# Re-ordered projection takes, x loads on another queue, and the pooling mixer's y between two blocks

**Profile.** The page is one execution under the profiler, slowest core; times in us unless marked ns, Lnnn a source line. Parts: engine busy times, 40 slices in busy tenths (PEclk is TensorE's granted clock), DMA queues, the critical chain, the costliest instruction groups (busy, mean ns, idle before and its releaser), DMA issues.

```text
span 1225.7 us, 21960 instructions; the slowest of 8 cores (1219.2 to 1225.7 us)
## 1 busy us (share of the span) xinstructions
PE 1075.9 (88%) x5888; PEld 444.5 (36%) x5888; DVE 937.4 (76%) x1208; ACT 881.6 (72%) x1215; POOL 173.1 (14%) x221
## 2 busy tenths in 40 slices
PE   4779898999878999889889889889889887998997
PEld 1324343443343343333333333333333332333443
DVE  3666776423547999999999999999999998994332
ACT  3243232347658999999999999999999998885223
POOL 2004555355400000000000000000000000001335
PEclk9989998999999999999999999999999997998999
DMA  8996667720000000000000000000000004501223
GB/s 160 240 203 165 166 162 170 161 56 10 1 23 13 17 11 18 10 10 18 10 10 18 10 10 19 10 10 19 10 10 10 1 2 69 95 1 35 78 74 116
DMA packets 67334, 68.36 MB, mean 56 GB/s; under 512 B 38672, under 2 KB 55056, under 8 KB 66320
## 3 DMA queue, kind: packets, MB, share of 16 engines
q1 hardware_dynamic: 63472, 50.35, 15.0%
q0 software_dynamic: 3312, 16.25, 8.3%
q10 hardware_dynamic: 432, 0.35, 0.1%
HBM read 66.41 MB, written 16.78 MB: 68 GB/s over the span
## 4 chain that ended last, share of the span: by engine, by line
PE 49%; ACT 19%; issue 13%; DVE 12%; DMA 4%; POOL 1%; ACTq 1%; DVEq 0%; SPq 0%; POOLq 0%
PE ps L529 8%; ACT E L839 8%; PE ps L558 6%; PE ps L483 5%; PE ps L607 5%; PE ps L624 5%; PE ps L593 4%; PE ps L649 4%; ACT spb L846 4%; PE ps L509 4%; DMA Win<-a_w_in 3%; ACT lnv L824 3%; PE ps L611 3%; DVE ab L1081 2%; PE ps L526 2%
## 5 line engine op out<-in xcount | busy, mean ns | idle before, releaser
L839 ACT ACTIVATE E<-ps 128x1024 f32<-128x1024 f32 (+1 forms) x320 | 306.6, 958 | 16.9 <-PE ps L611 12.0
L1071 DVE SCALAR_TENSOR_TENSOR E<-E,U 128x1024 f32<-128x1024 f32 (+1 forms) x160 | 178.4, 1115 | 18.6 <-ACT E L839 5.1
L846 ACT ACTIVATE spb<-E 128x1024 bf16<-128x1024 f32 (+1 forms) x160 | 159.3, 996 | 18.8 <-DVE E L1071 17.0
L607 PE MATMUL ps<-QT,KT 64*128 64x512 bf16 (+1 forms) x640 | 120.6, 368 | 42.4 <-ACT E L839 38.0
L483 PE MATMUL ps<-xh,Win 128*128 128x512 bf16 x512 | 122.5, 394 | 18.3 <-DVE xh L944 8.9
L649 PE MATMUL ps<-ab,Vt 128*64 128x512 bf16 (+1 forms) x704 | 125.7, 369 | 2.7 <-DVE ab L1081 2.1
L624 PE MATMUL ps<-spb,cstb 128*128 128x256 bf16 (+1 forms) x384 | 89.7, 329 | 35.8 <-ACT spb L846 32.3
L1065 DVE TENSOR_SCALAR U<-E 128x1024 f32<-128x1024 f32 (+1 forms) x160 | 101.0, 631 | 2.8 <-ACT E L839 2.8
L350 POOL DMA_DIRECT2D xh<-b_w_out x1 | 0.6, 567 | 696.0 <-PE ps L649 696.0
L368 POOL TENSOR_SCALAR wsb<-wst,vecs_sb 128x256 bf16<-128x256 f32 x128 | 75.0, 589 | 150.3 <-DMA wst<-w_kv 108.6
L1081 DVE SCALAR_TENSOR_TENSOR ab<-E,gb_y 128x1024 bf16<-128x1024 f32 x65 | 79.4, 1222 | 15.6 <-ACT gb_y L861 14.6
(11 more groups left out here) (100 smaller groups left out, 1762.7 us busy)
## 6 DMA issues: line engine op xcount, KB each, us to landing
wst<-w_kv SPq DMA_DIRECT2D x64, 128.0 KB, 3.2
wst<-b_w_in SPq DMA_DIRECT2D x64, 128.0 KB, 3.0
outT<-xT_sb SPq DMA_DIRECT2D x32, 256.0 KB, 2.2
xT_sb<-xT SPq DMA_DIRECT2D x3, 2048.0 KB, 16.2
Win<-a_w_in POOLq DMA_DIRECT2D x8, 512.0 KB, 20.3
xT_sb<-xT SPq DMA_DIRECT2D x4, 512.0 KB, 9.6
Wout<-a_w_out POOLq DMA_DIRECT2D x1, 2048.0 KB, 58.7
Wgate<-ple_gate_w POOLq DMA_DIRECT2D x1, 2048.0 KB, 76.4
```

The costliest lines, as they stand in the source:

```text
L607: ins = e.matmul(ps[:, h, lo:TT], KT2[c % 2][p0:p0 + 64, sk * 256 + par:sk * 256 + 256:2], QT2[c % 2][p0:p0 + 64, qt * TT + lo:(qt + 1) * ...
L839: e.activation(out=dst[:, :, lo:TT], in_=ps[:, 0:2, lo:TT], func=AF.Exp).then_inc(a_e, 1)
L846: e.activation(out=spb[n % 2][:, :, lo:TT], in_=E1[n % 2][:, :, lo:TT], func=AF.Ln).then_inc(a_sp, 1)
L1071: e.scalar_tensor_tensor(E1[n % 2][:, :, lo:TT], E1[n % 2][:, :, lo:TT], 1.0, U0[:, :, lo:TT], ALU.add, ALU.mult).then_inc(v_p, 1)
```

**Old kernel.**

| | before |
|---|---|
| time, median of 3 (us) | 1226.52 (1226.39 to 1227.66) |
| profiled execution: time / span of its slowest core (us) | 1226.75 / 1225.7 |
| TensorE, VectorE, ScalarE busy, share of the span | 88%, 76%, 72% |
| stretch 400 to 1050 us: TensorE, VectorE, ScalarE busy (us) | 576.29, 615.33, 617.93 |
| stretch 130 to 175 us (mixer): TensorE, VectorE busy (us) | 42.03, 31.06 |
| stretch 30 to 60 us: TensorE busy (us), DMA GB/s | 21.50, 243 |

**Reference program.**

```python
# layer 0 (A)
h = rms_norm(x, a_norm);  u, z = split(h @ w_in)
pooled[g] = trailing_mean(u[g], w in (2, 4, 8, 16)) - u[g]      # 4 groups of 256 channels
x = x + ((pooled @ w_group * scale) * silu(z)) @ w_out
x = x + (p[0] @ ple_w[0]) * sigmoid(x @ ple_gate_w[0])
# layer 1 (B), 16 heads of 64
k, v = split(rms_norm(x, kv_norm) @ w_kv);  k = rms_norm(k per head)
q, z = split(rms_norm(x, b_norm) @ b_w_in); q = rms_norm(q per head)
A[t, s] = beta[t, s] * prod_{s<j<t} (1 - beta[t, j]),  beta = sigmoid(q.k / 8), s < t
x = x + ((A @ v) * silu(z)) @ w_out
x = x + (p[1] @ ple_w[1]) * sigmoid(x @ ple_gate_w[1])
# x: (8, 2048, 1024)
```

**Patch.** The takes of the next pair alternate between v and the others instead of running k, q, v, z. x of tiles 1 to 3 is loaded on GpSimd's queue, tile 1 before the last two chunks of Win, tiles 2 and 3 after Wout; SyncE's queue then holds only the weight rounds, after the last chunk of Win. VectorE does the two y of a pooling group between the two pooled blocks of the next group instead of after both. In the first takes ScalarE does the roots of a take ahead of the pass of the next where a v take lies between, and the statistics matmul comes within the take that follows. The odd squares of tile 0 move from ScalarE to VectorE.

```diff
@@ -40,10 +40,18 @@
 NT = NC_ * NS
 
 
+
+
 FIRST = [('k', 0), ('k', 1), ('q', 0), ('q', 1), ('v', 0), ('v', 1), ('k', 2), ('q', 2), ('v', 2),
-         ('k', 3), ('q', 3), ('v', 3), ('z', 0), ('z', 1), ('z', 2), ('z', 3)]
-REST = [(nm, t) for nm in 'kqvz' for t in range(4)]
-TAKES = [(c, nm, t) for c in range(NC_) for nm, t in (FIRST if c == 0 else REST)]
+         ('k', 3), ('q', 3), ('v', 3)]
+REST = [('k', 0), ('v', 0), ('k', 1), ('k', 2), ('k', 3), ('v', 1), ('q', 0), ('q', 1),
+        ('q', 2), ('v', 2), ('q', 3), ('z', 0), ('z', 1), ('v', 3), ('z', 2), ('z', 3)]
+
+LOOP0 = [(0, 'z', 0), (1, 'k', 0), (1, 'v', 0), (0, 'z', 1), (1, 'k', 1), (1, 'k', 2), (1, 'v', 1), (0, 'z', 2),
+         (1, 'k', 3), (1, 'q', 0), (1, 'v', 2), (0, 'z', 3), (1, 'q', 1), (1, 'q', 2), (1, 'v', 3), (1, 'q', 3),
+         (1, 'z', 0), (1, 'z', 1), (1, 'z', 2), (1, 'z', 3)]
+N0 = len(FIRST)
+TAKES = [(0, nm, t) for nm, t in FIRST] + LOOP0 + [(c, nm, t) for c in range(2, NC_) for nm, t in REST]
 take_at = {k: i for i, k in enumerate(TAKES)}
 
 act_at, stat_at = {}, {}
@@ -54,10 +62,6 @@
         stat_at[_i] = len(stat_at)
 
 
-
-N0 = 12
-
-
 def ready(c, nm):
     return max(take_at[c, nm, t] for t in range(4)) + 1
 
@@ -72,7 +76,7 @@
 LOADS = sorted(((c, nm) for c in range(1, NC_) for nm in 'kqvz'), key=lambda s: ready(s[0] - 1, s[1]))
 
 
-G_MOVE = (NC_ - 2) * NS + 10
+G_MOVE = (NC_ - 2) * NS + 14
 
 
 OUT0 = ((0, 1), (2, 3), (4,), (5, 6, 7))
@@ -101,11 +105,13 @@
     if c == 0:
 
         return N0 + i, 0, 2 if TAKES[N0 + i][1] == 'v' else 1
-    if i < 8:
-        return take_at[c + 1, 'kq'[i // 4], i % 4], 0, 1
-    if i < 16:
-        return take_at[c + 1, 'v', (i - 8) // 2], 3 * (i % 2), 1
-    return take_at[c + 1, 'z', i - 16], 0, 1
+
+    t = N0 + NS + (c - 1) * len(REST)
+    for nm, _ in REST:
+        if i < (2 if nm == 'v' else 1):
+            return t, 3 * i, 1
+        i -= 2 if nm == 'v' else 1
+        t += 1
 
 
 def v_taken(n):
@@ -253,7 +259,7 @@
     d_wsb = [sem(f"d_wsb{i}") for i in range(RD)]
     d_wout1, d_wgate1, d_wple1, d_out = sem("d_wout1"), sem("d_wgate1"), sem("d_wple1"), sem("d_out")
     g_init = sem("g_init")
-    a_sq, p_sq = sem("a_sq"), sem("p_sq")
+    a_sq, v_sq, p_sq = sem("a_sq"), sem("v_sq"), sem("p_sq")
     a_ln, a_rstd = sem("a_ln"), sem("a_rstd")
     v_xh = sem("v_xh")
     p_uz, a_uz = sem("p_uz"), sem("a_uz")
@@ -286,11 +292,8 @@
         e = nc.sync
         for i in range(NC_ // 2):
             e.dma_start(out=xT[:, 0, 2 * i:2 * i + 2, :], in_=xT_d[0, :, 2 * i:2 * i + 2, :]).then_inc(d_x0[i], 16)
-        for tt in range(1, NTT):
-
-            e.wait_ge(d_win[2 * tt + 1], 16)
-            e.dma_start(out=xT[:, tt, :, :], in_=xT_d[tt]).then_inc(d_x[tt], 16)
-
+
+        e.wait_ge(d_win[NC_ - 1], 16)
         for r in range(len(ROUNDS) + RD):
             if r >= RD:
                 nm, cg, kc = ROUNDS[r - RD]
@@ -322,12 +325,16 @@
 
         e.wait_ge(d_x0[1], 16)
         for c in range(NC_):
+            if c == NC_ - 2:
+                pool_xload(e, 1)
             e.dma_start(out=Win[:, c, :, :, :], in_=awin_d[c]).then_inc(d_win[c], 16)
             if c == 1:
                 e.dma_start(out=Wg[:], in_=awg_d).then_inc(d_wg, 16)
 
                 e.memset(ubuf[:, :, 0:HALO], 0.0).then_inc(g_init, 1)
         e.dma_start(out=Wout0[:], in_=awout_d).then_inc(d_wout0, 16)
+        pool_xload(e, 2)
+        pool_xload(e, 3)
         e.dma_start(out=Wple0[:], in_=plew_d[0]).then_inc(d_wple0, 16)
         e.dma_start(out=Wgate0[:], in_=gate_d[0]).then_inc(d_wgate0, 16)
         e.wait_ge(d_vecs, 16)
@@ -358,6 +365,9 @@
             if tt + 2 < NTT:
                 e.wait_ge(p_ple, 64 + 16 * (tt + 1))
                 pool_pload(e, 1, tt + 2)
+
+    def pool_xload(e, tt):
+        e.dma_start(out=xT[:, tt, :, :], in_=xT_d[tt]).then_inc(d_x[tt], 16)
 
     def pool_scale(e, r):
         nm, cg, kc = ROUNDS[r]
@@ -418,11 +428,12 @@
         for t in range(N0):
             for part in range(6 if TAKES[t][1] == 'v' else 3):
                 pe_take(e, t, part)
-            if t >= 1 and t - 1 in stat_at:
-                pe_stat(e, t - 1)
-            if t < 4:
-                pe_rms(e, 2 * NTT - 1, 2 * t, 4)
-                pe_rms(e, 2 * NTT - 1, 2 * t + 1, 4)
+
+                if part == 2 and t - 1 in stat_at:
+                    pe_stat(e, t - 1)
+            if 1 <= t <= 4:
+                pe_rms(e, 2 * NTT - 1, 2 * t - 2, 4)
+                pe_rms(e, 2 * NTT - 1, 2 * t - 1, 4)
 
         e.wait_ge(v_f, N0 - 2)
         pe_qk(e, 0, 0)
@@ -465,7 +476,10 @@
         if c == 0 and k == 2 * NTT - 1:
 
             e.wait_ge(v_tm, 30)
-        e.wait_ge(a_sq, NC_ * k + c + 1)
+        if k == 0 and c % 2 == 1:
+            e.wait_ge(v_sq, c // 2 + 1)
+        else:
+            e.wait_ge(a_sq, c // 2 + 1 if k == 0 else NC_ * k + c + 1 - NC_ // 2)
         e.matmul(ps[:, bank, :], ond, sqb[c % 2][:], start=(c == 0), stop=(c == NC_ - 1)).then_inc(p_sq, 1)
 
     def pe_front(e, tt, g):
@@ -656,7 +670,7 @@
         e.dma_start(out=cstb[:], in_=cst_d).then_inc(d_cst, 16)
         e.dma_start(out=vecs[:], in_=vecs_d).then_inc(d_vecs, 16)
         e.dma_start(out=rcf[:], in_=rc_d).then_inc(d_rc, 16)
-        for c in range(NC_):
+        for c in range(0, NC_, 2):
             act_sq(e, 0, c)
         act_rstd(e, 0, 7)
         for tt in range(NTT):
@@ -685,14 +699,19 @@
 
         todo = [t for t in range(N0) if t in act_at]
         for a in range(len(todo) + 1):
+
+            gap = a >= 1 and (a == len(todo) or todo[a] > todo[a - 1] + 1)
             if a < 4:
                 act_sq(e, 2 * NTT - 1, 2 * a)
                 act_sq(e, 2 * NTT - 1, 2 * a + 1)
-            if a == 3:
+            if gap:
+                act_pass2(e, todo[a - 1])
+                act_pass3(e, todo[a - 1])
+            if a == 4:
                 act_rstd(e, 2 * NTT - 1, 4)
             if a < len(todo):
                 act_pass1(e, todo[a])
-            if a >= 1:
+            if a >= 1 and not gap:
                 act_pass2(e, todo[a - 1])
                 act_pass3(e, todo[a - 1])
         for n in range(NT + 2):
@@ -863,19 +882,26 @@
 
     def dve_program():
         e = nc.vector
+        for c in range(1, NC_, 2):
+            e.wait_ge(d_x0[c // 2], 16)
+            if c >= 2:
+                e.wait_ge(p_sq, c - 1)
+            e.tensor_tensor(sqb[1][:], xap(c, 0), xap(c, 0), ALU.mult).then_inc(v_sq, 1)
         for c in range(NC_):
             dve_xh0(e, 0, c)
         e.wait_ge(d_rc, 16)
         e.wait_ge(g_init, 1)
         nadd = 0
         for tt in range(NTT):
-            nadd = dve_front(e, tt, 0, nadd)
+            nadd = dve_front(e, tt, 0, 0, nadd)
+            nadd = dve_front(e, tt, 0, 1, nadd)
             for g in range(4):
-                if g + 1 < 4:
-                    nadd = dve_front(e, tt, g + 1, nadd)
                 if g < 3:
+
+                    nadd = dve_front(e, tt, g + 1, 0, nadd)
                     dve_y0(e, tt, 2 * g)
                     dve_y0(e, tt, 2 * g + 1)
+                    nadd = dve_front(e, tt, g + 1, 1, nadd)
                     if tt > 0:
                         for n in OUT0[g]:
                             dve_out0(e, tt - 1, n)
@@ -949,43 +975,42 @@
         e.wait_ge(g_xadd, NC_ * tt + c + 1)
         e.tensor_tensor(xh1[:, c, tt * TT:(tt + 1) * TT], xap(c, tt), rstd[NTT + tt], ALU.mult).then_inc(v_xh, 1)
 
-    def dve_front(e, tt, g, nadd):
+    def dve_front(e, tt, g, cl, nadd):
...
+        if cl == 1 and tt + 1 < NTT:
```

More of the change, by code:

```diff
@@ L950, in dve_xh1 @@
         e.tensor_tensor(xh1[:, c, tt * TT:(tt + 1) * TT], xap(c, tt), rstd[NTT + tt], ALU.mult).then_inc(v_xh, 1)
-    def dve_front(e, tt, g, nadd):
+    def dve_front(e, tt, g, cl, nadd):
         w = POOL_W[g]
         L = HALO + TT
[L955 to L972, removed]
-            e.wait_ge(v_add, nadd)
[L975 to L988, removed]
@@ new lines, in dve_front @@
+        c = 2 * g + cl
+        e.wait_ge(a_uz, 16 * tt + 2 * c + 1)
+        if tt > 0:
+            e.wait_ge(v_halo, NC_ * (tt - 1) + c + 1)
+        src = ubuf[:, c, :]
+        step, lo, bi = 1, 0, 0
+        while step < w:
+            lo2 = lo + step
+            dst = sAB[bi]
+            if step > 1:
+                e.wait_ge(v_add, nadd)
+            elif NC_ * tt + c >= 1:
+                e.wait_ge(v_pool, NC_ * tt + c)
+            e.tensor_tensor(dst[:, lo2:L], src[:, lo2:L], src[:, lo2 - step:L - step], ALU.add).then_inc(v_add, 1)
+            nadd += 1
+            src, bi, lo, step = dst[:, :], bi ^ 1, lo2, 2 * step
@@ new lines, in dve_front @@
+        e.wait_ge(v_add, nadd)
+        if tt > 0 or g >= 2:
+            t2, g2 = (tt, g - 2) if g >= 2 else (tt - 1, g + 2)
+            e.wait_ge(p_om, om_at['m', t2, 2 * g2 + 1] + 1)
+        ins = e.scalar_tensor_tensor(pooled[g % 2][:, cl, :], src[:, HALO:HALO + TT], 1.0 / w, ubuf[:, c, HALO:HALO + TT],
```

(9 more changed lines are left out.)

**After the run.** Faster: a run takes 1.2% less time than it did.

The changed kernel takes 1212.11 us (median of 4 runs, 1210.16 to 1216.15) for 1226.45 us of the kernel before beside it: a ratio of 0.988, 95% interval 0.9841 to 0.9918. It is 14.3 us faster (by the interval 10 to 20 us); the forecast was 1212.

A forecast was written before the change was run, and what follows sets the result against it. The prediction took ScalarE and VectorE to bind the attention loop, and the wait for Win the start. Its terms summed as 1226.5 - 9 - 3 - 2 - 1 = 1211.5 us; predicted 1212 us, range 1196 to 1229.

The forecast's parts named there:

- the loop: Attention loop: alternating takes let one engine's slack serve the other, a third of at most 28 us: -9 us.
- the first takes: Takes ahead of the attention loop: the roots where a v take lies between, -1 us.
- layer 0: Layer 0, the start and the pooling mixer: net -3 us and -2 us.
- the start: Start of layer 0: Win earlier, against weight rounds competing with x of tile 2; net -3 us.
- the mixer: Pooling mixer: one pooled block of about 3 us comes off before y, but PE has little idle there: -2 us.
- the estimate of 4 to 8: Start of layer 0: only x of tile 1 stays ahead of the last Win chunks, gaining 4 to 8 us.
- the feared late x of tile 2: Layer 0, strongest contrary case: x2 lands some 15 us late behind the weight rounds, the loop gains nothing, 1234 us.

**Why the prediction was right in its sum and wrong in its terms.**

**The measured outcome.** The kernel is 14.3 us faster because the first takes of layer 1 (the projections ahead of the attention loop) lost 7.0 us (42.3 to 35.3 from the first take to E, the loop's first exponential) and the attention loop 5.2 us (732.2 to 727.0). The faster layer 0 adds nothing that shows on the slowest core: with all of layer 0 put back the kernel still took 1212.51 us, for 1212.11. The forecast of 1212 us had 9 us for the loop, 1 for the first takes and 5 for layer 0. That terms which were wrong in opposite directions add up to the measured sum is luck.

**First takes: the term was sized at 1 us and measured 7.** The forecast named the roots and put them at 1 us without a working. What it missed is that ScalarE's late roots hold TensorE up. TensorE's timeline of the kernel before (core 5), from the take that follows two v takes:

```profile
346.81 1.89 PE L558 MATMUL ps<-xh,wsl_k 128*128 128x512 bf16 x8
351.65 2.32 PE L558 MATMUL ps<-xh,wsl_q 128*128 128x512 bf16 x8 [2.96 <-DVE QT L1058]
...
363.90 1.95 PE L554 MATMUL ps<-wsl_v,xh 128*128 128x128 bf16 x32 [1.02 <-DVE QT L1058]
...
368.53 0.29 PE L607 MATMUL ps<-QT,KT 64*128 64x256 bf16 x2 [2.47 <-DVE QT L1058]
```

ScalarE at that time:

```profile
344.80 0.63 ACT L824 ACTIVATE lnv<-lnv 128x512 f32<-128x512 f32 x1
348.85 0.60 ACT L803 ACTIVATE sqk<-ps 128x512 bf16<-128x512 f32 x1 [3.42 <-PE ps L558]
349.34 0.59 ACT L818 ACTIVATE lnv<-ps 128x512 f32<-128x512 f32 x1
```

It is a ring of waits. ScalarE stands 3.42 us before the square of the k take, which TensorE has yet to finish, while the root of the q take, whose statistics matmul ran at 344.58 us, stands behind it. VectorE cannot write q without the root, and TensorE waits 2.96 us for q before it may use the bank again. The changed kernel (core 1), TensorE and then ScalarE:

```profile
344.02 1.89 PE L572 MATMUL ps<-xh,wsl_k 128*128 128x512 bf16 x8
345.75 1.89 PE L572 MATMUL ps<-xh,wsl_q 128*128 128x512 bf16 x8
...
361.89 0.29 PE L621 MATMUL ps<-QT,KT 64*128 64x256 bf16 x2 [1.79 <-DVE QT L1083]
```

```profile
341.46 0.58 ACT L837 ACTIVATE lnv<-ps 128x512 f32<-128x512 f32 x1
342.13 0.63 ACT L843 ACTIVATE lnv<-lnv 128x512 f32<-128x512 f32 x1
...
346.07 0.60 ACT L822 ACTIVATE sqk<-ps 128x512 bf16<-128x512 f32 x1 [2.10 <-PE ps L572]
```

The root is done at 342.8 us, before the take behind the v takes starts, and the q take follows without a wait. With only this root order put back the stage took 38.9 us, with the places of the statistics and of tile 3's sums among the matmuls put back too 41.7: 3.6 us are the roots, another 2.8 come with the places on TensorE, and 0.6 is left over.

A part of these 7.0 us came by TensorE's clock. The granted clock from the first take to the first E was 0.91 or 0.92 on every core before and 0.95 after; on core 5 before it was 0.68 from 351.6 to 357.0 us, behind 4.6 us in which TensorE, waiting for q, was busy for 1.70. In the kernel before with 96 rounds one core had 0.96 and took 40.6 us for the stage, the others 0.92 and 42.1 to 43.0, so that an estimated 1.5 to 2.4 us of the 7.0 are clock. With only the roots put back the clock stayed at 0.96 on every core, and with the places on TensorE put back too it was 0.92 on six of them, so this share lies in the 2.8 us.

**Loop: the mechanism was right, the size wrong.** The forecast took ScalarE's gaps in v steps (steps that hold a take of v, which gives ScalarE no work), about 4 us of a round of 92, as the pool to draw from, and a third of it, 9 us in all, as the gain. The loop gained 5.2 us, of which the order of the takes brought 3.6: a round gained 0.7 us (92.0 to 91.3), and with the takes back in the order k, q, v, z it lost them again (92.0). The stretch 640 to 732 us, about one round, core 4; the columns are TensorE, its loads, VectorE, ScalarE, GpSimd, TensorE's clock, DMA. Before:

```profile
640.00:732.00 92.00, 81.64 (x512) 33.31 (x511) 87.23 (x104) 88.01 (x117) 0.00 (x0) 1.00 0.04 13
```

After:

```profile
640.00:732.00 92.00, 81.47 (x512) 33.50 (x520) 88.49 (x106) 88.04 (x118) 0.00 (x0) 1.00 0.05 13
```

VectorE had only 92.00 - 87.23 = 4.77 us of idle time and now has 3.51; ScalarE had 3.99 and has 3.96. The forecast named VectorE as nearly full and still let a third of ScalarE's gaps through. Steps with three passes still take 5.14 us of ScalarE. That so little idle time on either engine is what kept the gain at 0.7 us a round is argued from these lines; no run tested it.

The 1.6 us of the loop that the order of the takes does not explain lie mostly in the last round of steps, which has no takes: 85.1 us before, 84.0 after. It went with TensorE's clock. The first to the last E of the last 20 steps, core 4, before and after:

```profile
1011.68:1096.79 85.11, 75.65 (x364) 24.42 (x362) 80.74 (x94) 71.98 (x83) 2.24 (x4) 0.88 0.35 59
```

```profile
999.52:1082.90 83.38, 70.89 (x358) 23.89 (x362) 80.87 (x95) 71.61 (x82) 2.16 (x4) 0.94 0.37 61
```

The granted clock of this round was 0.88 on all eight cores before and 0.90 to 0.96 after; after, the core at 0.96 took 83.1 us and the one at 0.90 took 84.9. Before, on core 4, the clock stood at 0.50, the lower of its two levels, from about 1020 to 1040 us, behind 5 us in which TensorE was busy for 2.53. With the old order of the takes the round had 0.92 to 0.96 too, so the order is not why it rose; why it did stays open.

**Layer 0: the step that failed was to add its gain to the end.** The sum carried 3 us net for the start (Win loaded earlier) and 2 for the mixer (the rest of layer 0 up to its output projection). The gain at the mixer's end was larger than forecast, 10.6 us. Win, layer 0's input weights, arrived 5.5 us earlier (medians of the cores), within the estimate of 4 to 8, and the feared late x of tile 2 did not come: ScalarE showed no wait for it between 60 and 140 us (cores 1 and 4). But GpSimd works in program order, and its adds of the first gated embedding, which follows the mixer, stand behind the 128 rounds in which it scales layer 1's weights. Those ended at 246.8 us before and 250.2 after (medians), although they began 16.4 us earlier: while x, Wout and Wgate still moved, rounds trickled (6 to 11 done by 97 us over the eight cores, 5 to 9 before; medians 7.5 and 6), and from there on the rest went at about 1.27 us each, (250.2 - 97) / 120.5, for 1.23 before, (246.8 - 97) / 122. On every core of the changed kernel the last gate matmul of that embedding starts 72.5 to 73.7 us after the last round, so the 10 us by which the rounds' end differs between cores (243.1 to 253.2) is the 10 us between the cores' spans. With 96 rounds for 128, leaving out z's weights and the work on them, the changed kernel took 1201.09 us and its first take started 11.1 us earlier than that of the kernel before with 96, which took 1224.18 us.

When the rounds end differs from one execution to the next. In three further profiles with the changed layer 0 and 128 rounds (other parts of the change put back) they ended at 243.2 to 246.7 us, and the first take started at 316.2 to 319.7 us, 3 to 7 us before the 323.0 of the kernel before; in those too the adds ran back to back behind the last round on every core. So the 10.6 us of the mixer became 0 to 7 at the first take, as the rounds ended. Why they end when they do, no run shows.

The timeline of GpSimd in the kernel before would have told it ahead of time (core 1; the last round, then the first adds):

```profile
248.49 0.48 POOL L368 TENSOR_SCALAR wsb<-wst,vecs_sb 128x256 bf16<-128x256 f32 x1 [0.61 <-DMA wst<-b_w_in]
249.68 2.50 POOL L379 TENSOR_TENSOR xT_sb<-xT_sb,ubuf 128x512 f32<-128x512 f32 x2 [0.71 <-DVE ubuf L1018]
```

The last round ends 0.7 us before the first add is wanted. Over the eight cores this slack was 0 (on two) to 5.9 us; a mixer that ends 10 us earlier could bring no more than that, unless the rounds ended earlier too.

On the rounds' early start: in the kernel before the first weight loads, issued at 58.12 us behind x on SyncE's queue, let GpSimd scale the first of them at 85.25 us; alone on that queue, issued at 49.78 us, the first landed after 14.88 us, at 64.66, while Wgate, on GpSimd's queue since 18.1 us, took 73.5 us to land. The Trainium skill, page "DMA: Bandwidth & Descriptors", section "Queues, rings and completion order", says that a DMA engine takes turns between the queues that have work for it, packet by packet. This trace agrees: another queue's backlog slowed the loads but did not hold them to its end.

**What to carry to other kernels.**

Before a gain in one stage is added to the end, look on every engine for the work that stands in program order between that stage and the next, and at how long before it is wanted it ends; here GpSimd's last weight round ended 0 to 5.9 us ahead, and 10.6 us of mixer were worth nothing on the slowest core. Where two engines are both over 94% busy, expect little of a better mix: the fuller one had 4.0 us of idle time in 92 here, and 0.7 us were won. Where work without a pass on an engine stands between two takes, finish the older take there before waiting for the newer: these few lines were worth 3.6 us, as much as the whole new order of the takes.

**What the runs showed of the hardware.**

VectorE pays for a direct dependence, and other work hides it. In the changed kernel (core 4), U (which is E + 1) followed by a copy of a v take and then by the product E that reads U, and U followed by that product directly:

```profile
649.62 0.69 DVE L1090 TENSOR_SCALAR U<-E 128x1024 f32<-128x1024 f32 x1
650.22 0.42 DVE L1065 TENSOR_TENSOR Vt<-ps,Vt 128x256 bf16<-128x256 f32 x1
650.55 1.22 DVE L1096 SCALAR_TENSOR_TENSOR E<-E,U 128x1024 f32<-128x1024 f32 x1
...
653.49 0.69 DVE L1090 TENSOR_SCALAR U<-E 128x1024 f32<-128x1024 f32 x1
654.28 1.23 DVE L1096 SCALAR_TENSOR_TENSOR E<-E,U 128x1024 f32<-128x1024 f32 x1
```

The reader, which waits for U's semaphore, starts 0.79 us after U's start, the unrelated copy 0.60 us: 0.19 us per step. Between 400 and 1050 us on this core it was 0.79 to 0.88 us in all 86 direct pairs and 0.60 or 0.61 in all 29 with another operation between. With the copy between, the product starts 0.93 us after U, so the copy of 0.42 us costs 0.14. The Trainium skill, page "VectorE: DVE Perf Modes", section "The DRAIN you can't avoid", reports for eight chained copies that a semaphore after each costs nothing extra; these rows differ, and the measurement decides.
